# An even decoder layer rebuilt as one pipeline: token-group convolution, recurrence in 128-row chunks, gates made ahead

## The diff under test

The convolution is done by token group: for each group of 512 tokens all four channel blocks (`conv_unit`), with the output projection of the group before (`conv_out`) between them. The unit of q, k and decay work (`job_*`) is no stage any more: 16 jobs are started five steps ahead of the recurrence's step, the first five during the last convolution group, the others between the recurrence's own matmuls. The recurrence has 16 chunks of 128 rows, referred to the chunk's middle so that exponents stay within 64 rows. V and g are projected for 128 rows at once, with weight tiles laid out as 4 x 512 columns instead of 8 x 256. Sigmoids become Silu and Tanh, with scale and bias folded into the Ln and Exp activations; the norm's Sqrt and reciprocal become a power on GpSimd. All eight PSUM banks are used in rotation (`abank`). The weight ring has 12 slots, of which 6 are loaded at first, and later tiles of x wait for weight tiles. Behind the even layer only buffers are placed differently (in the retention, `y1` lies over rotary temporaries). The arena is 16144 instead of 18000 elements wide. In the diff below most removed lines are cut.

```diff
-def build_program(SL, NS=9):
+def build_program(SL, NS=12):
...
     W = WStream(S, nc, wlist, NS, dr["wtiles"])
+    W.limit = 6
     W.pump()
...
+    def abank():
+        i = cnt["any"] % 8
+        cnt["any"] += 1
+        return pm[i], r_pm[i]
+    def tabank():
+        p, rp = abank()
+        return p[:, :].bitcast(BF16), rp
...
     for t in range(4, T):
-        S.dma("sp", h[:, t, :], xv[:, t, :], writes=[r_h[t]])
+        S.dma("sp", h[:, t, :], xv[:, t, :], reads=[W.res[2 if t < 8 else 5]], writes=[r_h[t]])
...
-    it = 0
-    for cp in range(2):
...
-        for g in range(NG):
...
-    phase()
...
-    def stageA(it, hh, g):
...
-    S.barrier()
-    AR.off = markA
...
-    def chunk_gen(c):
...
-    for i in range(NCH + 8):
...
+    lower_bounds()
+    np0 = NormPipe(nmw[:, 0, :], tabank)
+    npf = NormPipe(nfw[:, 0, :], tabank)
+    gwn = FA.alloc(512)
+    r_gwn = Res()
+    S.dma("sp", gwn, dr["hgrn_norm_w"].partition_broadcast(128), writes=[r_gwn])
...
+    qs, th, lg, ex = ([FA.alloc(GS) for _ in range(2)] for _ in range(4))
...
+    wcv = {(nm, cp): W.next((nm, cp)) for cp in range(2) for nm in "abc"}
+    weo = []
+    wqf = []
+    def conv_unit(g, cc):
+        it = g * 4 + cc
         gsl = slice(g * GS, (g + 1) * GS)
         rhs = [hnT[:, k, gsl] for k in range(KD)]
+        cs = slice((cc % 2) * 128, (cc % 2 + 1) * 128)
+        ps = {}
+        for nm in "acb":
+            _, w, rw = wcv[(nm, cc // 2)]
+            p, rp = abank()
+            PROJ(p[:, 0:GS], [w[:, k, cs] for k in range(KD)], rhs, [rw] + hn_reads(g), [rp])
+            ps[nm] = (p, rp)
+        u, ru = ub[cc], r_ub[cc]
+        if g > 0:
+            ACT(u[:, 0:2], u[:, GS:GS + 2], AF.Copy, [ru], [ru])
+        asb, rasb = a_sb[it % 2], r_asb[it % 2]
+        tc_, rtc = tcv[it % 2], r_tcv[it % 2]
+        ACT(asb, ps["a"][0][:, 0:GS], AF.Copy, [ps["a"][1]], [rasb])
+        TT("dve", u[:, 2:2 + GS], ps["c"][0][:, 0:GS], asb, ALU.mult, [ps["c"][1], rasb], [ru])
+        TS("dve", tc_, u[:, 2:2 + GS], cvw[:, 8 + cc:9 + cc], None, ALU.mult, None, [ru, r_cpk], [rtc])
+        STT(tc_, u[:, 1:1 + GS], cvw[:, 4 + cc:5 + cc], tc_, ALU.mult, ALU.add, [ru, rtc, r_cpk], [rtc])
+        STT(tc_, u[:, 0:GS], cvw[:, cc:cc + 1], tc_, ALU.mult, ALU.add, [ru, rtc, r_cpk], [rtc])
+        TT("dve", mixc[g % 2][:, cc, :], ps["b"][0][:, 0:GS], tc_, ALU.mult, [ps["b"][1], rtc], [r_mixc[g % 2][cc]])
+    def out_tile_add(t, lhs, wts, reads):
+        for half in range(2):
+            p, rp = abank()
+            PROJ(p[:, :], lhs, [wts[j // 2][1][:, j % 2, half * 512:(half + 1) * 512] for j in range(4)],
+                 reads + [w_[2] for w_ in wts], [rp])
+            hs = h[:, t, half * 512:(half + 1) * 512]
+            TT("dve", hs, p[:, :], hs, ALU.add, [rp, r_h[t]], [r_h[t]])
+    def conv_out(t):
+        b, sl = (t // TPG) % 2, slice((t % TPG) * 128, (t % TPG + 1) * 128)
+        out_tile_add(t, [mixc[b][:, j, sl] for j in range(4)], weo, r_mixc[b])
+    NJ = 4 * NG
+    def job_proj(j):
+        g, hh = j // 4, j % 4
+        if g == 0:
+            wqf.append(W.next(("qf", hh)))
+        iw, w, rw = wqf[hh]
+        rhs = [hnT[:, k, g * GS:(g + 1) * GS] for k in range(KD)]
+        pq, rpq = abank()
+        PROJ(pq[:, 0:GS], [w[:, k, 0:128] for k in range(KD)], rhs, [rw] + hn_reads(g), [rpq])
+        pf, rpf = abank()
+        PROJ(pf[:, 0:GS], [w[:, k, 128:256] for k in range(KD)], rhs, [rw] + hn_reads(g), [rpf])
         if g == NG - 1:
+            W.done(iw)
+        ACT(qs[j % 2], pq[:, 0:GS], AF.Silu, [rpq], [r_qs[j % 2]])
+        ACT(th[j % 2], pf[:, 0:GS], AF.Tanh, [rpf], [r_th[j % 2]], scale=0.5)
+    def job_log(j):
+        g, hh = j // 4, j % 4
+        b = j % 2
+        ACTB(lg[b], th[b], AF.Ln, small[:, HS + hh:HS + hh + 1], small[:, HB + hh:HB + hh + 1],
+             [r_th[b], r_small], [r_lg[b]])
+    def job_scan(j):
+        g, hh = j // 4, j % 4
+        b = j % 2
+        S.op("dve", lambda e: e.tensor_tensor_scan(out=ex[b], data0=smask[:, 0:GS], data1=lg[b], initial=0.0,
+                                                   op0=ALU.mult, op1=ALU.add), [r_lg[b], r_sm], [r_ex[b]])
+        CP("dve", edge[:, hh, 8 * g + 1:8 * g + 9], ex[b].rearrange("p (c j) -> p c j", j=64)[:, :, 63],
+           [r_ex[b]], [r_edge[hh]])
+        first = ex[b].rearrange("p (c j) -> p c j", j=128)[:, :, 0:64]
+        mid = edge[:, hh, 8 * g + 1:8 * g + 9].rearrange("p (c two) -> p c two", two=2)[:, :, 0:1]
+        TT("pool", first, first, mid.to_broadcast([128, TPG, 64]), ALU.subtract, [r_ex[b], r_edge[hh]], [r_ex[b]])
+    def job_exp(j):
+        hh = j % 4
+        b = j % 2
+        ACT(lg[b], ex[b], AF.Exp, [r_ex[b]], [r_lg[b]], scale=-1.0)
+        ACTB(ex[b], ex[b], AF.Exp, 1.0, small[:, LNC + hh:LNC + hh + 1], [r_ex[b], r_small], [r_ex[b]])
+    def job_decay(j):
+        g, h0 = j // 4, j % 4
+        e2 = edge[:, h0:h0 + 2, 8 * g:8 * g + 8].rearrange("p h (c two) -> p h c two", two=2)
+        g2 = G[:, h0:h0 + 2, 4 * g:4 * g + 4]
+        TT("dve", g2, e2[:, :, :, 0], e2[:, :, :, 1], ALU.add, r_edge[h0:h0 + 2], [r_G[g][h0 // 2]])
+    def job_decay_exp(j):
+        g, h0 = j // 4, j % 4
+        g2 = G[:, h0:h0 + 2, 4 * g:4 * g + 4]
+        ACT(g2, g2, AF.Exp, [r_G[g][h0 // 2]], [r_G[g][h0 // 2]])
+    def job_prod(j):
+        g, hh = j // 4, j % 4
+        b = j % 2
+        STT(kt[g % 2][:, hh, :], th[b], 1.0, lg[b], ALU.subtract, ALU.mult, [r_th[b], r_lg[b]], [r_kt[g % 2][hh]])
+        TT("pool", qt[g % 2][:, hh, :], qs[b], ex[b], ALU.mult, [r_qs[b], r_ex[b]], [r_qt[g % 2][hh]])
+    def jobs_early(i):
+        j = i + 5
+        if i % 2 == 1:
+            for jj in (j - 2, j - 1):
+                if 0 <= jj < NJ:
+                    job_prod(jj)
+    def jobs_mid(i):
+        j = i + 5
+        if 0 <= j < NJ:
+            job_proj(j)
+        if i % 2 == 0:
+            for jj in (j - 1, j):
+                if 0 <= jj < NJ:
+                    job_log(jj)
+                    job_scan(jj)
+            if 0 <= j - 1 < NJ:
+                job_decay(j - 1)
+    def jobs_late(i):
+        j = i + 5
+        if i % 2 == 0 and 0 <= j - 1 < NJ:
+            job_exp(j - 1)
+            job_exp(j)
+            job_decay_exp(j - 1)
+    for g in range(NG):
+        for cc in range(4):
+            if np0.n < T + 3:
+                np0.step()
+            if g == NG - 1:
+                jobs_early(cc - 5)
+            conv_unit(g, cc)
+            if g == 0 and cc == 1:
+                W.limit = len(W.lst)
+                W.pump()
+            if g == 1 and cc == 0:
+                weo.extend(W.next(("eo", i)) for i in range(2))
+            if g >= 1:
+                conv_out((g - 1) * TPG + cc)
+            if g == NG - 1:
+                jobs_mid(cc - 5)
+                jobs_late(cc - 5)
+    for w_ in wcv.values():
+        W.done(w_[0])
+    jobs_early(-1)
+    conv_out(T - 4)
+    conv_out(T - 3)
+    jobs_mid(-1)
+    conv_out(T - 2)
+    conv_out(T - 1)
+    jobs_late(-1)
+    for w_ in weo:
+        W.done(w_[0])
+    AR.off = mark
+    TS("pool", gwn, gwn, -1.0, 1.0, ALU.mult, ALU.mult, [r_gwn], [r_gwn])
     whi = [W.next(("hi", i)) for i in range(2)]
     whg = [W.next(("hg", i)) for i in range(2)]
     weo = [W.next(("eo", 2 + i)) for i in range(2)]
...
+    maskB = cmask[:, 64:128].unsqueeze(1).to_broadcast([128, 4, 64])
+    maskA = cmask[0:64, 0:64].unsqueeze(1).to_broadcast([64, 4, 64])
+    expo = nst[:, 62:63].to_broadcast([128, 4])
+    o_ps = {}
+    def heads(t):
+        b = (t // TPG) % 2
+        sl = slice((t % TPG) * 128, (t % TPG + 1) * 128)
+        return qt[b], kt[b], r_qt[b], r_kt[b], sl
+    def chunk_scores(t):
+        q_, k_, rq, rk, sl = heads(t)
+        lo = slice(sl.start, sl.start + 64)
+        hi = slice(sl.start + 64, sl.stop)
+        pt, rpt = tabank()
         for hh in range(4):
+            TR(pt[:, hh * 128:(hh + 1) * 128], k_[:, hh, sl], 128, [rk[hh]], [rpt], inc=(hh == 3))
+        ps, rps = abank()
+        pv = ps[:, :].rearrange("p (h i) -> p h i", h=4)
         for hh in range(4):
+            MM(pv[:, hh, 64:128], k_[:, hh, sl], q_[:, hh, hi], True, True, [rk[hh], rq[hh]], [rps], False)
+            MM(pv[0:64, hh, 0:64], k_[:, hh, lo], q_[:, hh, lo], True, True, [rk[hh], rq[hh]], [rps], hh == 3)
+        sT, rsT = sTc[t % 2], r_sTc[t % 2]
+        TT("dve", sT[:, :, 64:128], pv[:, :, 64:128], maskB, ALU.mult, [rps, r_cm], [rsT])
+        TT("dve", sT[0:64, :, 0:64], pv[0:64, :, 0:64], maskA, ALU.mult, [rps, r_cm], [rsT])
+        CP("dve", ktc[t % 2], pt[:, 0:512], [rpt], [r_ktc[t % 2]])
+    def chunk_vg(t):
+        lhs = [hnT[:, k, t * 128:(t + 1) * 128] for k in range(KD)]
+        pv, rpv = abank()
+        PROJ(pv[:, :], lhs, [whi[k // 4][1][:, k % 4, :] for k in range(KD)], [whi[0][2], whi[1][2], r_hn[t]], [rpv])
+        ACT(V_c[t % 2], pv[:, :], AF.Copy, [rpv], [r_Vc[t % 2]])
+        pg, rpg = abank()
```

(152 more changed lines are left out.)

197 lines of the change are left out of this document (31 added, 166 removed).

## What the kernel has to compute

```python
# layer 0 (even); D = 1024, S = 2048; matmuls in bf16, accumulated in f32
hn = rmsnorm(h)
a, b, c, q, f, i, g = split(hn @ even_w_in)      # each 512 wide
u = c * a
y_conv = b * (w0*u[t-2] + w1*u[t-1] + w2*u[t])   # per channel
# HGRN2, 4 heads of 128x128 state
q = silu(q); logf = log(lb + (1-lb)*sigmoid(f)); k = 1 - exp(logf); v = i
b = cumsum(logf within the chunk)
o = (q*exp(b)) @ state + tril((q*exp(b)) @ (k*exp(-b)).T) @ v
state = exp(b_last) * state + (k*exp(b_last-b)).T @ v
y_rec = o * rsqrt(mean(o*o per head)+eps) * norm_w * silu(g)
h = h + concat(y_conv, y_rec) @ even_w_out
h = h + ffn(rmsnorm(h))                          # SwiGLU, hidden 2816
# layer 1 (odd): retention with rotary and group norm, then FFN; final rmsnorm
```

## The kernel as it stood

| quantity | before |
|---|---|
| profiled execution | 2187.6 us, span 2185.4 us |
| PE busy | 1957.2 us (90%) |
| DVE busy | 1144.1 us (52%) |
| ACT busy | 721.0 us (33%) |
| POOL busy | 605.5 us (28%) |
| chain that ended last | PE 77%, DVE 10%, issue 6%, ACT 3% |

### One profiled run, no edit

The page is one execution under the profiler, slowest core; times in us unless marked ns, Lnnn a source line. Parts: engine busy times, 40 slices in busy tenths (PEclk is TensorE's granted clock), DMA queues, the critical chain, the costliest instruction groups (busy, mean ns, idle before and its releaser), DMA issues.

```text
span 2185.4 us, 34142 instructions; the slowest of 8 cores (2164.6 to 2185.4 us)
## 1 busy us (share of the span) xinstructions
PE 1957.2 (90%) x11102; PEld 1075.7 (49%) x11304; DVE 1144.1 (52%) x2194; ACT 721.0 (33%) x1265; POOL 605.5 (28%) x724
## 2 busy tenths in 40 slices
PE   3899659999899999999997997997977799999998
PEld 2343237777344444445564564564654344444443
DVE  3655546766453333426675675675666351322317
ACT  2103766666311111013164263263355201011013
POOL 4200213343300000005654653654655300000002
PEclk8888779999899999999998998998999999999999
DMA  9221100000422233121302203103100322222103
GB/s 228 46 33 32 20 10 1 1 1 2 63 39 44 44 49 44 30 39 20 59 1 39 45 2 57 27 1 55 29 1 1 69 39 39 39 48 39 30 1 154
DMA packets 23725, 83.24 MB, mean 38 GB/s; under 512 B 2880, under 2 KB 3136, under 8 KB 23552
## 3 DMA queue, kind: packets, MB, share of 16 engines
q0 software_dynamic: 16704, 60.82, 17.3%
q1 hardware_dynamic: 6560, 20.13, 2.9%
q10 hardware_dynamic: 288, 0.10, 0.0%
HBM read 133.47 MB, written 8.39 MB: 65 GB/s over the span
## 4 chain that ended last, share of the span: by engine, by line
PE 77%; DVE 10%; issue 6%; ACT 3%; DMA 2%; POOL 1%; DVEq 0%; SPq 0%; ACTq 0%; POOLq 0%
PE pm L367 74%; DVE h L386 2%; PE pm L376 2%; DMA h<-x 2%; ACT arena L380 2%; DVE hnT L386 1%; DVE arena L390 1%; DVE arena L386 1%; DVE arena L396 1%; POOL arena L386 1%; ACT L380 1%; DVE arena L392 1%; DVE arena L588 1%; DVE arena L954 1%; ACT junk L382 0%
## 5 line engine op out<-in xcount | busy, mean ns | idle before, releaser
L367 PE MATMUL pm<-hnT,wring 128*128 128x512 bf16 x3887 | 900.3, 392 | 56.8 <-DVE hnT L386 27.2
L380 ACT ACTIVATE arena<-pm 128x512 f32<-128x512 f32 (+4 forms) x528 | 305.5, 592 | 1120.8 <-PE pm L367 1042.6
L367 PEld LDWEIGHTS pm<-hnT,wring 128*128 128x128 bf16 x3968 | 396.7, 100 | 554.3 <-issue 152.4
L386 DVE TENSOR_TENSOR arena<-pm,arena 128x256 f32<-128x256 f32 (+3 forms) x544 | 261.4, 513 | 593.1 <-PE pm L367 532.5
L367 PE MATMUL pm<-wring,arena 128*128 128x512 bf16 x2059 | 505.9, 394 | 60.3 <-DVE h L386 30.4
L386 POOL TENSOR_TENSOR arena<-arena 128x512 bf16<-128x512 f32 (+3 forms) x320 | 349.3, 1093 | 482.6 <-ACT arena L380 249.4
L386 DVE TENSOR_TENSOR h<-pm,h 128x512 f32<-128x512 f32 x448 | 308.2, 689 | 188.3 <-PE pm L367 182.4
L367 PE MATMUL pm<-wring,hnT 128*128 128x256 bf16 (+1 forms) x3072 | 370.9, 281 | 27.4 <-POOL arena L386 23.7
L367 PEld LDWEIGHTS pm<-wring,arena 128*128 128x128 bf16 x2176 | 205.8, 100 | 309.5 <-issue 111.1
L367 PEld LDWEIGHTS pm<-wring,hnT 128*128 128x128 bf16 (+1 forms) x3072 | 317.4, 105 | 71.5 <-issue 39.0
L107 POOL DMA_DIRECT2D wring<-wtiles x116 | 63.0, 551 | 846.8 <-PE pm L367 844.5
(11 more groups left out here) (42 smaller groups left out, 618.9 us busy)
## 6 DMA issues: line engine op xcount, KB each, us to landing
wring<-wtiles POOLq DMA_DIRECT2D x116, 512.0 KB, 7.6
h<-x SPq DMA_DIRECT2D x16, 512.0 KB, 32.9
out<-arena SPq DMA_DIRECT2D x16, 512.0 KB, 2.6
xn<-positions SPq DMA_DIRECT2D x4, 256.0 KB, 6.1
arena<-ret_norm_w SPq DMA_DIRECT2D x4, 256.0 KB, 10.3
arena<-norm_final_w SPq DMA_DIRECT2D x1, 512.0 KB, 11.4
smask<-c_smask SPq DMA_DIRECT2D x1, 256.0 KB, 29.8
arena<-c_rmask SPq DMA_DIRECT2D x1, 256.0 KB, 9.8
```

Source lines behind the costliest of these rows:

```text
L367: S.op("pe", lambda e: e.matmul(out, lhsT=lhsT, rhs=rhs, start=start, stop=stop), reads, writes, inc)
L380: S.op("act", lambda e: e.activation(out=out, in_=in_, func=func, scale=scale), reads, writes)
L386: S.op(eng, lambda e: e.tensor_tensor(out=out, in0=in0, in1=in1, op=op), reads, writes)
```

## Forecast, written ahead of the run

TensorE was taken to bound the even layer: 24 us start, 173 convolution, about 220 recurrence, ending near 417 instead of 562 us, 145 less. With later stages unchanged, it predicted 2045 us, range 1990 to 2090.

## Timing with the edit

The edit saved 6.8% of the run time.

The changed kernel took 2052.89 and 2050.89 us; against the kernel before (four executions now, 2200.3 us median, 2190.6 to 2210.2) the ratio is 0.9325, with a 95% interval of 0.9233 to 0.9418. Two more executions, at 2256.44 and 2312.75 us, had one die at a mean granted clock of 0.81 to 0.85 and are left out of the comparison.

What follows compares the result with a forecast made beforehand.

Steps and rivals of the forecast that it cites:

- The stage is absorbed: Even layer: stageA goes as a stage; its 256 matmuls of 512 columns fill the recurrence, ScalarE's 9 to 10 us staying below TensorE's.
- Half the columns for V and g: Recurrence: 1024 V and g matmuls of 256 columns become 256 of 512, 54 us instead of at least 107.
- The recurrence: 220 us forecast: Large matmuls 118 us, small matmuls and transpositions some 60, output projection's waits 32; about 220 us at clock 0.95.
- The cause given for that wait: Recurrence: output projection waits for ScalarE's copy, queued behind logarithms and 1.28 us table loads, about 2 us a chunk.
- The convolution: the step that failed: Even layer: after the first 24 us, matmuls 150 us, transpositions some 17, waits 6; 173 us, ending near 197.
- The later stages are unchanged: Behind the even layer: the later stages stay as they were, so the layer's 145 us carry through.
- The strongest way to be slower: Recurrence: Silu, Tanh, Ln, Exp each reload tables, ScalarE sets some 23 us a chunk, kernel about 2230 us; slower 0.02.

## Looking back

### Why the prediction was right, and where its terms were off

The forecast was 2045 us, from an even layer ending at 417 us instead of 562; measured were 2051 to 2053 us, with the layer ending at 403 us (median of the cores) instead of 552 to 572. The direction and the mechanism were right; several terms were off, in both directions, and that the total came within 8 us is luck. The 562 us was read too early as well: on core 2, from which it was read, the last output projections of the old layer ran to 571 us, and the first FFN matmul came at 571.1 us.

**The main cause.** The time comes from the even layer, and there from TensorE: the stage that made q, k and decays, 115.8 us long with 62 us of TensorE work in it, is gone as a stage, and the recurrence absorbed most of its matmuls because its V and g projections need half the columns. With V and g projected twice, which puts the columns back, the layer ended 47.6 us later (450.4 us), of 55 us that 256 matmuls of 0.216 us make. With the twelve later q, k and decay jobs run in bursts of four instead of one at a time between other matmuls, it ended 25.2 us later (428.0 us), and a burst showed 14 us of matmuls and 14.1 us of waiting, 7 us a job, the pace of the old stage. Together these two are about 73 of the 150 us, if they add up, which no run tested. The rest was read from the traces and not tested alone: the five jobs that run ahead of the recurrence, the halved number of small matmuls in 16 chunks instead of 32, the drained pipeline at the old stage's end (TensorE stood still for 26.6 us ahead of the old recurrence), and a convolution that no longer waits 9.0, 5.3 and 4.6 us for the next 512 tokens, probably since each group of tokens now brings four units of work instead of two. That convolution makes up for its start 10 us later and for 17 us of job matmuls in it. Nor was the rotation of eight PSUM banks, the ring of 12 slots or the change of ScalarE's functions taken back alone. These are the waits in the kernel before, on TensorE of core 5 (start, duration, instruction, count, idle time before it):

```profile
51.74 7.14 PE L367 MATMUL pm<-hnT,wring 128*128 128x512 bf16 x24 [9.00 <-DVE hnT L386]
...
71.09 7.70 PE L367 MATMUL pm<-hnT,wring 128*128 128x512 bf16 x24 [5.25 <-DVE hnT L386]
...
90.37 54.91 PE L367 MATMUL pm<-hnT,wring 128*128 128x512 bf16 x240 [4.62 <-DVE hnT L386]
...
289.76 5.89 PE L367 MATMUL pm<-wring,hnT 128*64 128x256 bf16 x32 [26.61 <-POOL arena L386]
```

**The stage is absorbed: right.** The step said that 256 matmuls of 512 columns fit into the recurrence since ScalarE has 9 to 10 us of work for a chunk. ScalarE was busy for 118 of 229 us, 7.4 us a chunk and so less than the step said, TensorE for 181.

**Half the columns for V and g: right.** 54 us instead of at least 107 was the step; putting them back cost 47.6 us.

**The recurrence: 220 us forecast, 229 measured.** The output projection's wait was put at 32 us and was 33.4. The sum had no other waits; there were 6.3 us for the first V and g weights, whose ring slots the convolution's weights hold until its last unit, and 8 us for VectorE. TensorE's work was put at 178 us at full clock, with a clock of 0.95 for the whole; TensorE was busy for 181 us at a clock of 0.91. So the work itself was put too high: small matmuls and transpositions took 2.85 us in a chunk at full clock (298.3 to 311 us on core 5), an estimate of 46 us in 16 chunks instead of 60. Work forecast too large and waits and clock forecast too good partly cancelled here too.

**The cause given for that wait: incomplete.** The step blamed ScalarE's copy of the transposed chunk, which queues behind a table load and two logarithms. With that copy put ahead of the logarithms an output projection in the middle of the recurrence waited only 0.49 us, yet the layer ended no earlier (406 against 403 us, within the spread of the cores) and two chunks took 30.9 us as before: TensorE's waits for ScalarE fell from 33 to 14 us, and those for VectorE, which still had to read a PSUM bank, rose from 8 to 30. With VectorE's scans put last as well and the exponentials in the next step, it ended 15 us later; in that step the exponentials waited 3.9 us for GpSimd and V's copy stood behind them. What the runs show is that the wait moves to another engine and another instruction when one of the chain (logarithm, scan, subtraction, exponential) is issued elsewhere; which link sets the 30.9 us of two chunks stays open.

**The convolution: the step that failed.** It was to start at 24 us and take 173 us at a clock of 0.81, as core 2 showed it before. It started at 36 us and took 137 us at 1.00. The clock of 0.81 belonged to that execution and those cores: on core 5 the kernel before had 1.00 from 100 to 225 us. So the convolution was forecast 36 us too long. Some 22 us of this is the clock (592 matmuls at 254 instead of 216 ns), taken from a row whose clock was one execution's and not the stage's; some 10 us is the transpositions, put at 17 us and measured at 7; the rest is waits, put at 6 us and measured at 1.6. The later start came from a transposition of token tile 4 ahead of the first unit in TensorE's queue, its x being loaded behind three weight tiles; with the unit put first, matmuls began at 26 us, but waits at group borders moved the recurrence's start from 173.4 to 178.5 us. Without the staging of the loads they began at 28 us and the layer ended at 400 instead of 403 us, within the spread of the cores. The staging is not where the gain is.

**The later stages are unchanged: right in work, not in time.** The instructions are the same. Six cores took 1621 to 1628 us for them against 1611 to 1618 before, and why these 7 to 17 us a core were added stays open. The two slowest cores, 4 and 5, took 1648 us against 1612: their clock was 0.81 during the first 157 us of the FFN, which cost them 20 to 28 us against the others and set the measured time. The forecast had 1628 us behind the layer. So a layer that ended 14 us earlier than forecast and 20 us more behind it left the total 6 to 8 us above the forecast. That these nearly cancelled is luck: the forecast had no term for a fall of the clock in the FFN.

**The strongest way to be slower** was a table load for each of Silu, Tanh, Ln and Exp, by which ScalarE would set a pace of 23 us a chunk. The recurrence had 13 loads of 1.28 us in 16 chunks, 17 us on an engine that was idle for 111, and a chunk took 14.3 us.

### What to carry to other kernels

A stage that keeps TensorE busy for half of its time can be dissolved into a neighbour, and a first estimate of the gain is its length less the TensorE time of its matmuls (here 115.8 less 62 us); count only what the neighbour's own TensorE work leaves room for. A clock read from one core of one execution isn't a property of the stage: look at the same stage on the other cores before it goes into a sum. Doubling a matmul group is a cheap way to learn whether its columns are on the path. A wait named after one instruction can be a wait for a whole chain: here moving ScalarE's copy, and then two scans and their exponentials with it, moved the wait each time and shortened nothing.

### What the hardware showed

The granted clock has a level of 0.81 of 2.4 GHz, beside 1.2 and 2.4 GHz, that comes and goes in dense stretches of the same kernel. Core 5 of the changed kernel, engines' columns as above, around its end:

```profile
550.00:560.00 10.00, 10.00 (x39) 4.13 (x38) 2.31 (x4) 1.79 (x3) 0.00 (x0) 0.81 0.04 7
560.00:570.00 10.00, 10.00 (x40) 4.20 (x39) 3.56 (x6) 1.19 (x2) 0.00 (x0) 0.83 0.00 0
570.00:580.00 10.00, 10.00 (x48) 4.54 (x47) 3.06 (x6) 2.31 (x4) 1.06 (x2) 1.00 0.36 60
```

39 matmuls in 10 us become 48 with no gap in the work. Cores 4 and 5 had it from about 408 to 568 us, cores 6 and 7 of the same die had 1.00 there with the same work, as this row of core 7 shows:

```profile
550.00:560.00 10.00, 10.00 (x48) 4.51 (x46) 3.00 (x5) 1.98 (x4) 0.77 (x2) 1.00 0.69 107
```

The Trainium skill, "TensorE: Matmul & The Clock Gate", section "Seeing it yourself", tells of a limiter that takes a whole die to 13/16 (0.8125) of the clock once three of its cores run dense matmuls, and holds it while the load lasts. The level agrees with the 0.81; that the whole die is taken, and that it lasts as long as the load, don't agree with this trace.

In the recurrence a wait of 3.31 us (278.9 to 282.2 us on core 5, nothing on TensorE) was followed by some 6 us at 1.2 GHz. From the output projection to the first matmul of the jobs TensorE then took 9.9 us (282.2 to 292.2) against 7.0 in the next chunk (298.3 to 305.3), so by this estimate the wait cost about its own length once more. The same columns, stretches of 1.7 us:

```profile
280.20:281.90 1.70, 0.00 (x0) 0.00 (x0) 0.91 (x1) 1.70 (x3) 0.00 (x0) 1.00 0.00 0
281.90:283.60 1.70, 1.39 (x6) 0.65 (x7) 1.60 (x3) 1.42 (x9) 0.96 (x1) 0.91 0.00 0
283.60:285.30 1.70, 1.70 (x9) 0.90 (x7) 1.28 (x6) 1.11 (x4) 1.29 (x4) 0.50 0.02 5
285.30:287.00 1.70, 1.70 (x9) 0.98 (x9) 1.49 (x4) 1.61 (x4) 1.70 (x2) 0.50 0.00 0
287.00:288.70 1.70, 1.70 (x6) 0.60 (x5) 1.60 (x5) 0.07 (x1) 0.31 (x1) 0.50 0.00 0
288.70:290.40 1.70, 1.70 (x6) 0.56 (x5) 1.39 (x5) 0.26 (x1) 0.00 (x0) 0.58 0.00 0
290.40:292.10 1.70, 1.70 (x15) 0.98 (x14) 1.06 (x2) 0.48 (x2) 0.00 (x0) 1.00 0.00 0
```

The clock column falls to 0.50 from 283.6 us on, after the work has begun again, and is back at 1.00 by 290.4 us.
